# Two weight chunks at a time behind three norms of a two-layer transformer kernel

## The chip, the core and the metric

The kernel runs on one core of a Trainium2 chip. The metric is the device time of one execution in microseconds, here the median of three runs. One further execution was profiled; all rows below are from it.

## What is computed

Two layers work on a latent stream of 256 tokens and a context stream of 256 tokens, 1024 channels each. Cut to what matters here:

```python
for layer in range(2):
    xn  = modulate(rmsnorm(h,  norm1_g), sh1, sc1)       # latent tokens
    xnc = modulate(rmsnorm(hc, norm1_g), csh1, csc1)     # context tokens
    z  = xn @ w_in[layer]                                # 1024 x 2304: conv, q, k, v columns
    zc = xnc @ w_in[layer]   # in layer 1 only the k and v columns (the last 256) for the context
    h  = h + g1 * (merge(conv(z), attention(z, zc)) @ w_out[layer])     # hc likewise in layer 0
    # then norm 2 and a feed-forward: SwiGLU (1024 -> 2816) in layer 0,
    # top 2 of 8 experts (1024 -> 1408) in layer 1
```

## The kernel before

Activations are kept transposed: 8 k-tiles of 128 channels on the partitions, 512 columns (256 latent tokens, then 256 context tokens). A product of f32 precision is made from three matmuls: the activations as xh + xl and the weights as wh + wl, with xh·wh, xl·wh and xh·wl added up in PSUM (`product`, L308 to L310).

**Chunks.** Weights come in chunks of 1024 x 256 (1 MiB), numbered through the kernel. SyncE loads chunk n into `raw[n % 2]` (L287) once `lo_done` says that chunk n - 2 has been split. ScalarE copies it to `wh` (`split_hi`, L275), once `gemm_done` says that the product of chunk n - 2 has ended, and VectorE subtracts to get `wl` (`split_lo`, L281). TensorE then does the chunk's 48 matmuls (8 k, two tiles of 128 outputs, three products) into the PSUM banks 2s and 2s + 1, s = n % 2. With 512 tokens a matmul has 512 columns, in layer 1 (latent tokens alone) 256; the chunk of the k and v columns has all 512 in both layers. `gemm_chunk` has k inside. `gemm_first`, used for the first chunk behind a norm, has k outside and waits at each k for that k of the normed activations; between the chunks nothing overlaps.

**Norms.** A norm squares h (`norm_sq`), sums over channels with ones on TensorE (`norm_pe`, L580), takes the root on ScalarE (L561) and the reciprocal on VectorE (L586). Then it goes through 16 units, one k of one stream of 256 tokens each, in the order k 0 latent, k 0 context, k 1 latent and so on. For a unit VectorE makes `tmp4` (L601), ScalarE writes xh (L573), and two units later VectorE writes xl (L606), which increments `xl`. Four buffers of `tmp4` turn. `gemm_first` waits for both units of a k.

**Order around the three norms.** Each engine has its own instruction stream, written out by hand, and runs it in order; a wait holds all that stands behind it. Behind the norm of layer 0, projection in, behind norm 2 of layer 0 (the up-projection), and behind the norm of layer 1, projection in, ScalarE and VectorE split the second chunk only after the norm's 16 units. Chunk j of the projection in is followed on TensorE by its share of the query and key norms (`qk_pe`: sums of squares behind chunks 2, 3 and 4, rotations behind 4, 5 and 6), on VectorE by `qk_dve` (reciprocal, scaling, rotation), on ScalarE by the eviction to z (`z_out`, L1797). In layer 1 the first three columns of the weights are 6, 7 (queries) and 8 (keys and values).

**Strips.** The modulation of layer 0's later groups is a product of the condition with w_ada, in 8 strips of 1 MiB for each of phases 1 and 2. GpSimd loads strip t into `strip_w[t % 3]` (L410), TensorE multiplies it (`strip_pe`, L419), and the load of strip t >= 3 waits until `strip_mm` is at least t - 1. `strip_mm` is 1 before strip 0 and grows by one with each strip. Strips 0 and 1 stand behind chunk 0, strips 2 and 3 behind chunk 1, 4 and 5 behind chunk 2, 6 and 7 behind chunk 3.

```python
STRIP_AT = {0: (1, 0, 2), 1: (1, 2, 4), 2: (1, 4, 6), 3: (1, 6, 8), 5: (2, 0, 3), 6: (2, 3, 6), 7: (2, 6, 8)}
...
            if t >= 3:
                pool.wait_ge(sem("strip_mm"), t - 1)
```

Of the kernel before, what the change touches and what calls it, by code (L numbers as in the profile page):

```python
# [15 lines left out]
P = 128  # L16
D = 1024
KT = D // P
SEQ, CTX = 256, 256
# [12 lines left out]
CW = 256  # L32
# [90 lines left out]
def hybrid_backbone(nc, x, c, ctx, c_ctx, w_ada, b_ada, norm1_g, norm2_g, w_in, conv_w, q_norm_g, k_norm_g,  # L123
# [5 lines left out]
    with ExitStack() as stack:  # L129
# [171 lines left out]

        def in_col(j):
            return (6, 7, 8, 0, 2, 4, 1, 3, 5)[j]

# [18 lines left out]
        def gemm_first(pe, n0, w, ready, between=None):  # L323
# [11 lines left out]
            last.then_inc(sem("gemm_done"), 1)  # L335

        def normed(layer, norm):
            return lambda k: (sem("xl"), 2 * KT * (2 * layer + norm) + 2 * k + 2)

# [214 lines left out]

        def norm_unit(key, u):
            return (u // 2, u % 2) if norm_w[key] == TOK else (u, 0)

# [5 lines left out]

        def norm_act(act, key, meanwhile=None):
            q, w = 2 * key[0] + key[1], norm_w[key]
            if key != (0, 0):
                root_act(act, key)
            if meanwhile:
                meanwhile(act)
            for u in range(KT * w // SEQ):  # L570
                k, s = norm_unit(key, u)
                act.wait_ge(sem("tn"), 2 * KT * q + u + 1)
                act.activation(x2[:, k, :] if key == (1, 1) else xh[:, k, span(s)], tmp4[:, u % 4, :], ACT.Identity,  # L573
                               bias=modc(key[0], s, 3 * key[1] + SH1, k)).then_inc(sem("xh"), 1)
# [8 lines left out]
        def root_dve(dve, key):  # L583
            q, w = 2 * key[0] + key[1], norm_w[key]
            dve.wait_ge(sem("std"), q + 1)
            dve.reciprocal(rstd[:, 0, 0:w], std[:, 0, 0:w]).then_inc(sem("rstd"), 1)  # L586

        def norm_dve(dve, key):
            q, w = 2 * key[0] + key[1], norm_w[key]
            layer, norm = key  # L590
            if key != (0, 0):
                root_dve(dve, key)
            dve.wait_ge(sem("rstd"), q + 1)
            dve.wait_ge(sem("gain_out"), mods_at[key])
            units = KT * w // SEQ
            for u in range(units + 2):
                if u < units:
                    k, s = norm_unit(key, u)
                    if u >= 4:
                        dve.wait_ge(sem("xh" if key == (1, 1) else "xl"), 2 * KT * q + u - 3)  # L600
                    dve.scalar_tensor_tensor(tmp4[:, u % 4, :], h[:, k, span(s)], gain[:, layer, norm, s, k:k + 1],  # L601
                                             rstd[:, 0, span(s)], ALU.mult, ALU.mult).then_inc(sem("tn"), 1)
                if u >= 2 and key != (1, 1):
                    k, s = norm_unit(key, u - 2)
                    dve.wait_ge(sem("xh"), 2 * KT * q + u - 1)
                    dve.scalar_tensor_tensor(xl[:, k, span(s)], tmp4[:, (u - 2) % 4, :],  # L606
                                             modc(layer, s, 3 * norm + SH1, k), xh[:, k, span(s)],
                                             ALU.add, ALU.subtract).then_inc(sem("xl"), 1)
# [19 lines left out]
        def qk_act(act, layer, c):  # L628
# [7 lines left out]
            for j in QK_SQ.get(c, ()):  # L636
                w = qk_w(layer, j)
                act.wait_ge(sem(f"z{layer}"), j // 2 + 1)
                if j >= 2:
# [956 lines left out]
        def _(sp):  # L1596
# [10 lines left out]

            n = first_chunk[0, "in"]
            load(sp, w_in_src(0, in_col(0)), n)
            for j in range(1, IN_CH):  # L1610
                load(sp, w_in_src(0, in_col(j)), n + j)
            for j in range(OUT_CH):
# [14 lines left out]
            for j in range(IN_CH):  # L1627
                load(sp, w_in_src(1, in_col(j)), n + j)
            for j in range(OUT_CH):
# [17 lines left out]
        def _(pe):  # L1647
# [21 lines left out]
            for layer in range(DEPTH):  # L1669
                w = width(layer)  # L1670
                n = first_chunk[layer, "in"]
                for j in range(IN_CH):
                    if j >= 2:
                        pe.wait_ge(sem(f"z{layer}"), j - 1)
                    if j == 0:
                        gemm_first(pe, n, w, normed(layer, 0))
                    else:
                        gemm_chunk(pe, n + j, 0, TOK if j == 2 else w)
                    qk_pe(pe, layer, j)
                    if layer == 0 and j in STRIP_AT:  # L1680
                        phase, k0, k1 = STRIP_AT[j]
                        for k in range(k0, k1):
                            strip_pe(pe, phase, k)
# [15 lines left out]
                if layer == 0:  # L1699
                    layer_1_strips(pe)  # L1700
                    for part, (c0, c1) in enumerate(PARTS):
                        n = first_chunk[0, f"up{part}"]

                        def pair(i, first):
# [5 lines left out]
                            if c0 == 0 and first:  # L1710
                                gemm_first(pe, n1, TOK, normed(0, 1))
                            else:
                                gemm_chunk(pe, n1, i, TOK)
                            if c0 or not first:
# [41 lines left out]
        def _(act):  # L1756
# [31 lines left out]
            mod_row_act(act, 0)  # L1788
            norm_act(act, (0, 0))
            for layer in range(DEPTH):  # L1790
# [9 lines left out]
                for j in range(IN_CH):  # L1800
                    split_hi(act, n + j + 1)
                    z_out(act, n + j, in_col(j), TOK if j == 2 else w)
                    qk_act(act, layer, j)
                    if layer == 0 and j in (3, 7):
                        mod_row_act(act, (j + 1) // 4)
                att_act(act, layer)
                n = first_chunk[layer, "out"]
                for j in range(OUT_CH):
# [6 lines left out]
                    if layer and j == OUT_CH - 1:  # L1815
                        m_hi(act, 0, 0, 0, 1)
                norm_sq(act, (layer, 1), KT - 2, KT)
                norm_act(act, (layer, 1), residual_act if layer else None)
                if layer == 0:
                    for part, (c0, c1) in enumerate(PARTS):  # L1820
                        n = first_chunk[0, f"up{part}"]

                        def pair(i, n0, p):

                            split_hi(act, n0 + 1, i)
                            act.wait_ge(sem("gemm_done"), n0 + 1 + 2 * i)
# [9 lines left out]
                        if part == 0:  # L1836
                            mod_row_act(act, 3)
                        pair(0, n, c0)
                        with act.Fori(0, c1 - c0 - 1) as i:
                            pair(i, n + 2, c0 + 1)  # L1840
                        n = first_chunk[0, f"down{part}"]
                        for j in range(c1 - c0):
                            split_hi(act, n + j + 1)
                    norm_sq(act, (1, 0))
                    norm_act(act, (1, 0))
                    mod_row_act(act, 4)
# [8 lines left out]
        def _(dve):  # L1855
# [16 lines left out]
            mod_out(dve, 0)  # L1872
            norm_dve(dve, (0, 0))
            for layer in range(DEPTH):
                w = width(layer)
                n = first_chunk[layer, "in"]
                for j in range(IN_CH):
                    split_lo(dve, n + j + 1)
                    qk_dve(dve, layer, j)
# [9 lines left out]
                for j in range(OUT_CH):  # L1889
# [14 lines left out]
                    if layer and j == OUT_CH - 2:  # L1904
                        m_lo(dve, 0, 0, 0, 0)
                        for k in range(KT):
                            last = dve.tensor_scalar(ada[:, 0, k * P:(k + 1) * P], ident, modc(1, 0, G2, k), None,
                                                     ALU.mult)
                        last.then_inc(sem("g2_diag"), 1)
                norm_dve(dve, (layer, 1))  # L1910
                if layer == 0:
                    for part, (c0, c1) in enumerate(PARTS):
                        n = first_chunk[0, f"up{part}"]

                        def pair(i, n0, p):
                            split_lo(dve, n0 + 1, i)
                            k = p - c0
# [14 lines left out]

                        pair(0, n, c0)
                        if part == 0:
# [8 lines left out]
                        for m in range(KT):  # L1943
# [4 lines left out]
                            for s in range(2):  # L1948
                                last = dve.scalar_tensor_tensor(h[:, m, span(s)], ps[:, m, span(s)],
                                                                modc(0, s, G2, m), h[:, m, span(s)], ALU.mult,  # L1950
                                                                ALU.add)
                            last.then_inc(sem("h_ffn"), 1)
                    norm_dve(dve, (1, 0))
            route_dve(dve)
# [58 lines left out]
```

## Time and profile before

| | us |
|---|---|
| median of three runs | 1279.01 (1278.01 to 1280.23) |
| the profiled execution, its own time | 1281.39 |
| the span in its trace | 1279.4 |
| TensorE matmuls busy | 1201.6 (94% of the span) |
| VectorE, ScalarE, GpSimd busy | 813.4, 594.0, 32.0 |
| mean granted TensorE clock | 0.976 |

All positions are microseconds from the start of the span. In the rows PE is TensorE's matmuls, PEld its weight loads, DVE VectorE, ACT ScalarE, POOL GpSimd; L601 is line 601 of the kernel; `x3` is a merged run of three instructions; in brackets stands the idle time of the engine before the row and who ended it. PEclk is the granted clock as a share of 2.4 GHz. A matmul's listed duration is longer than its distance to the next, as matmuls are pipelined.

### The profile page before, as it was taken

The page shows a single profiled execution, that of the slowest core. Times are in us where ns is not written, and L with a number is a line of the kernel's source. Part 1 is how long each engine was busy: PE and PEld are TensorE (multiplying, and loading weights), DVE is VectorE, ACT ScalarE, POOL GpSimd, SP SyncE. Part 2 cuts the span into 40 slices and gives each one's busy share as a digit, 9 for nine tenths or more (in the row PEclk, how much of TensorE's full clock was granted, in tenths as well). Part 3 has the DMA queues.
Part 4 walks back from the last instruction along what each step waited for, and adds up shares of the span by engine and source line. Part 5 has one row for each costly group of instructions (what it writes and reads, how often), then busy time and mean ns, then how long its engine had stood idle before and what let it go on. Part 6 is the DMA issues. An engine that isn't in the chain of part 4 may idle for free.

```text
span 1279.4 us, 15447 instructions
## 1 busy us (share of the span) xinstructions
PE 1201.6 (94%) x5968; PEld 968.5 (76%) x5968; DVE 813.4 (64%) x930; ACT 594.0 (46%) x674; POOL 32.0 (3%) x64
## 2 busy tenths in 40 slices
PE   4799999899999999999997999889999999999996
PEld 2477667675888888888884877778888888888884
DVE  3636457636555544233246577568888989889896
ACT  3422248624222211222215437457766776767761
POOL 0000000100100000000000000000000000000000
PEclk9799999799999999999999999889999999999999
DMA  8764610082655553332231340439989989989980
GB/s 345 261 249 160 235 33 2 30 332 66 206 188 198 196 197 99 99 98 98 99 99 37 118 142 1 160 145 331 345 326 336 375 314 340 369 313 345 364 307 36
DMA packets 95543, 255.70 MB, mean 200 GB/s; under 512 B 6335, under 2 KB 55671, under 8 KB 91383
## 3 DMA queue, kind: packets, MB, share of 16 engines
q1 hardware_dynamic: 86080, 212.77, 46.3%
q0 software_dynamic: 8064, 41.95, 8.6%
q8 instruction: 40, 0.66, 0.2%
q10 hardware_dynamic: 1334, 0.13, 0.1%
q14 instruction: 25, 0.20, 0.0%
HBM read 253.77 MB, written 1.05 MB: 199 GB/s over the span
## 4 chain that ended last, share of the span: by engine, by line
PE 85%; DVE 8%; ACT 3%; DMA 2%; issue 1%; ACTq 0%; SPq 0%; DVEq 0%
PE ps L308 24%; PE ps L310 24%; PE ps L309 23%; PE ps L766 3%; DMA raw<-in_w_in_dram 2%; PE ps L734 2%; PE ps L1211 1%; PE ps L751 1%; PE ps L580 1%; PE ps L419 1%; DVE tmp L601 1%; DVE wl L281 1%; DVE xl L606 1%; DVE mwl L1195 1%; PE ps L1249 1%
## 5 line engine op out<-in xcount | busy, mean ns | idle before, releaser
L1195 DVE TENSOR_TENSOR mwl<-mraw,mwh 128x2816 fp32r<-128x2816 f32 (+1 forms) x96 | 294.4, 3087 | 33.2 <-ACT mwh L1188 33.0
L308 PE MATMUL ps<-xh,wh 128*128 128x512 f32 (+1 forms) x768 | 288.1, 375 | 19.2 <-DVE xl L606 7.9
L309 PE MATMUL ps<-xl,wh 128*128 128x512 f32 (+1 forms) x768 | 282.2, 367 | 0.0
L310 PE MATMUL ps<-xh,wl 128*128 128x512 f32 (+1 forms) x768 | 282.0, 367 | 0.0
L1188 ACT ACTIVATE mwh<-mraw 128x2816 fp32r<-128x2816 f32 (+1 forms) x96 | 245.9, 2561 | 72.7 <-PE ps L310 71.8
L281 DVE TENSOR_TENSOR wl<-raw,wh 128x2048 fp32r<-128x2048 f32 x59 | 135.2, 2291 | 194.4 <-ACT wh L275 194.2
L308 PEld LDWEIGHTS ps<-xh,wh 128*128 128x128 f32 x768 | 147.8, 192 | 56.3 <-issue 17.2
L275 ACT ACTIVATE wh<-raw 128x2048 fp32r<-128x2048 f32 x59 | 112.6, 1908 | 123.6 <-PE ps L310 91.3
L310 PEld LDWEIGHTS ps<-xh,wl 128*128 128x128 f32 x768 | 147.7, 192 | 23.4
L309 PEld LDWEIGHTS ps<-xl,wh 128*128 128x128 f32 x768 | 147.9, 193 | 22.9 <-issue 0.7
L308 PE MATMUL ps<-mwh,xg_h 128*128 128x512 f32 (+1 forms) x384 | 144.9, 377 | 1.6 <-DVE hg L1438 1.6
L310 PE MATMUL ps<-mwh,xg_l 128*128 128x512 f32 (+1 forms) x384 | 144.0, 375 | 0.0
L309 PE MATMUL ps<-mwl,xg_h 128*128 128x512 f32 (+1 forms) x384 | 143.6, 374 | 0.0
L308 PEld LDWEIGHTS ps<-mwh,xg_h 128*128 128x128 f32 x384 | 72.2, 188 | 13.8 <-issue 1.9
L309 PEld LDWEIGHTS ps<-mwl,xg_h 128*128 128x128 f32 x384 | 72.1, 188 | 11.5
L310 PEld LDWEIGHTS ps<-mwh,xg_l 128*128 128x128 f32 x384 | 72.0, 187 | 10.5
L308 PE MATMUL ps<-mwh,ht_h 128*128 128x512 f32 x176 | 68.9, 391 | 4.0 <-DVE mwl L1195 4.0
L1797 ACT ACTIVATE z<-ps 128x1024 f32<-128x1024 f32 (+1 forms) x18 | 15.0, 833 | 119.5 <-PE ps L310 119.5
L309 PE MATMUL ps<-mwl,ht_h 128*128 128x512 f32 x176 | 68.6, 390 | 0.0
L310 PE MATMUL ps<-mwh,ht_l 128*128 128x512 f32 x176 | 68.6, 390 | 0.0
L308 PE MATMUL ps<-hid_h,wh 128*128 128x512 f32 x176 | 68.5, 389 | 0.0
L309 PE MATMUL ps<-hid_l,wh 128*128 128x512 f32 x176 | 68.5, 389 | 0.0
(232 smaller groups left out, 1425.6 us busy)
## 6 DMA issues: line engine op xcount, KB each, us to landing
mraw<-in_moe_w_dram SPq DMA_DIRECT2D x128, 704.0 KB, 6.5
raw<-in_ffn_w_dram SPq DMA_DIRECT2D x33, 1024.0 KB, 5.3
mraw<-in_moe_w_dram SPq DMA_DIRECT2D x24, 1024.0 KB, 6.3
mraw<-in_moe_w_dram SPq DMA_DIRECT2D x40, 512.0 KB, 7.6
strip_w<-in_w_ada_dram POOLq DMA_DIRECT2D x19, 1024.0 KB, 7.1
raw<-in_w_in_dram SPq DMA_DIRECT2D x18, 1024.0 KB, 5.4
ada<-in_w_ada_dram POOLq DMA_DIRECT2D x32, 512.0 KB, 5.4
raw<-in_w_out_dram SPq DMA_DIRECT2D x8, 1024.0 KB, 6.1
```

Source lines behind the costliest of these rows:

```text
L275: act.activation(wh[:, s, :], raw[:, s, :], ACT.Copy).then_inc(sem("hi_done"), 1)
L281: dve.tensor_tensor(wl[:, s, :], raw[:, s, :], wh[:, s, :], ALU.subtract).then_inc(sem("lo_done"), 1)
L308: pe.matmul(out_ap, lh, rh, start=first, stop=False)
L309: pe.matmul(out_ap, lh, rl, start=False, stop=False)
L310: return pe.matmul(out_ap, ll, rh, start=False, stop=last)
L419: last = pe.matmul(ps[32 * b:32 * b + 32, STRIP_BANK, :], cs_wide[:, k, :], strip_w[:, t % 3, b * 512:(b + 1) * 512], start=k == 0, stop=k ...
L580: pe.matmul(ps[:, norm_bank(key), 0:w], ones, tmp[:, k % 2, 0:w], start=k == 0, stop=k == KT - 1).then_inc(sem("sq_used"), 1)
L734: last = pe.matmul(ps[:, score_bank(u + r), 0:(k1 - k0) * P], z[rows, 12 + hd // 2, b * P:(b + 1) * P], kd[rows, hd // (HEADS // N_KV), k0 ...
L766: last = pe.matmul(ps[:, 4, (v % 2) * HD:(v % 2 + 1) * HD], pt[:, v % 2, i * P:(i + 1) * P], vtok[:, k0 + i, g * HD:(g + 1) * HD], start=i ...
L1188: act.activation(mwh[:, c % 3, 0:n], mraw[:, m_slot(c), 0:n], ACT.Copy).then_inc(sem("mhi"), 1)
L1195: dve.tensor_tensor(mwl[:, m_slot(c), 0:n], mraw[:, m_slot(c), 0:n], mwh[:, c % 3, 0:n], ALU.subtract).then_inc(sem("mlo"), 1)
L1797: act.activation(z[:, 2 * col:2 * col + 2, 0:w], ps[:, b:b + 2, 0:w], ACT.Copy).then_inc(sem(f"z{layer}"), 1)
```

## The change

`gemm_pair` takes the place of `gemm_first` and of the `gemm_chunk` of the second chunk behind the three norms. It has k outside and does the first chunk at k and the second at k - LAG, with LAG 3 in layer 0 and 4 in layer 1. For this the second chunk is split earlier: inside the first norm, ahead of its unit 6; ahead of the root and the reciprocal in the two others. In layer 0, with `continue` at chunk 0, the strips 0 to 3 all stand behind the pair.

The norm of layer 1 takes its eight latent units first and the context units then (`norm_unit`); the reciprocal is taken of the 256 latent columns first and of the 256 others between unit 7 and unit 8. As the context is normed later, the chunk with the key and value columns (8) moves from third to fourth in layer 1 (`in_col`, `KV_AT`), TensorE waits for the whole norm ahead of it, and so does the first square of the queries.

```diff
-        def in_col(j):
-            return (6, 7, 8, 0, 2, 4, 1, 3, 5)[j]
+        def in_col(layer, j):
+            return ((6, 7, 8, 0, 2, 4, 1, 3, 5), (6, 7, 0, 8, 2, 4, 1, 3, 5))[layer][j]
+
+        KV_AT = (2, 3)
...
+        LAG = (3, 4)
+
+        def gemm_pair(pe, n0, w, ready, layer):
+
+            for k in range(KT + LAG[layer]):
+                for c in range(2):
+                    kk = k - (LAG[layer] if c else 0)
+                    if not 0 <= kk < KT:
+                        continue
+                    s = (n0 + c) % 2
+                    if kk == 0:
+                        pe.wait_ge(sem("lo_done"), n0 + c + 1)
+                    if c == 0:
+                        pe.wait_ge(*ready(kk))
+                    for mt in range(2):
+                        a = kk * CW + mt * P
+                        last = product(pe, (wh[:, s, a:a + P], wl[:, s, a:a + P]), (xh[:, kk, 0:w], xl[:, kk, 0:w]),
+                                       ps[:, 2 * s + mt, 0:w], kk == 0, kk == KT - 1)
+                    if kk == KT - 1:
+                        last.then_inc(sem("gemm_done"), 1)
+
         def normed(layer, norm):
+            if (layer, norm) == (1, 0):
+                return lambda k: (sem("xl"), 4 * KT + k + 1)
             return lambda k: (sem("xl"), 2 * KT * (2 * layer + norm) + 2 * k + 2)
...
         def norm_unit(key, u):
+            if key == (1, 0):
+                return u % KT, u // KT
             return (u // 2, u % 2) if norm_w[key] == TOK else (u, 0)
...
-        def norm_act(act, key, meanwhile=None):
+        def early_at(key):
+            return 6 if key == (0, 0) else None
...
+                if u == early_at(key) and early_hi is not None:
+                    split_hi(act, early_hi)
...
+            w = SEQ if key == (1, 0) else w
             dve.reciprocal(rstd[:, 0, 0:w], std[:, 0, 0:w]).then_inc(sem("rstd"), 1)
...
-            dve.wait_ge(sem("rstd"), q + 1)
+            dve.wait_ge(sem("rstd"), q + 1 + (key == (1, 1)))
...
             for u in range(units + 2):
+                if u == early_at(key) and early_lo is not None:
+                    split_lo(dve, early_lo)
+                if u == KT and key == (1, 0):
+                    dve.reciprocal(rstd[:, 0, SEQ:TOK], std[:, 0, SEQ:TOK]).then_inc(sem("rstd"), 1)
+                    dve.wait_ge(sem("rstd"), q + 2)
...
             for j in QK_SQ.get(c, ()):
                 w = qk_w(layer, j)
-                act.wait_ge(sem(f"z{layer}"), j // 2 + 1)
+                if j == 0:
+                    act.wait_ge(sem("xl"), 2 * KT * (2 * layer + 1))
+                act.wait_ge(sem(f"z{layer}"), KV_AT[layer] + 1 if j == QK - 1 else j // 2 + 1)
...
                     if j == 0:
-                        gemm_first(pe, n, w, normed(layer, 0))
-                    else:
-                        gemm_chunk(pe, n + j, 0, TOK if j == 2 else w)
+                        gemm_pair(pe, n, w, normed(layer, 0), layer)
+                        continue
+                    if j == KV_AT[layer]:
+                        pe.wait_ge(sem("xl"), 2 * KT * (2 * layer + 1))
+                    if j >= 2:
+                        gemm_chunk(pe, n + j, 0, TOK if j == KV_AT[layer] else w)
+                    if j == 1:
+                        qk_pe(pe, layer, 0)
                     qk_pe(pe, layer, j)
                     if layer == 0 and j in STRIP_AT:
                         phase, k0, k1 = STRIP_AT[j]
+                        k0 = 0 if j == 1 else k0
                         for k in range(k0, k1):
                             strip_pe(pe, phase, k)
...
-                                gemm_first(pe, n1, TOK, normed(0, 1))
-                            else:
-                                gemm_chunk(pe, n1, i, TOK)
+                                gemm_pair(pe, n1, TOK, normed(0, 1), 0)
+                                return
+                            gemm_chunk(pe, n1, i, TOK)
...
-            norm_act(act, (0, 0))
+            norm_act(act, (0, 0), early_hi=1)
...
                 for j in range(IN_CH):
-                    split_hi(act, n + j + 1)
-                    z_out(act, n + j, in_col(j), TOK if j == 2 else w)
+                    if j:
+                        split_hi(act, n + j + 1)
+                    z_out(act, n + j, in_col(layer, j), TOK if j == KV_AT[layer] else w)
...
                 norm_sq(act, (layer, 1), KT - 2, KT)
+                if layer == 0:
+                    split_hi(act, n + OUT_CH + 1)
                 norm_act(act, (layer, 1), residual_act if layer else None)
...
+                        def pair(i, n0, p, start=False):
+
+                            if not start:
+                                split_hi(act, n0 + 1, i)
...
-                        pair(0, n, c0)
+                        pair(0, n, c0, part == 0)
...
                     norm_sq(act, (1, 0))
+                    split_hi(act, first_chunk[1, "in"] + 1)
                     norm_act(act, (1, 0))
...
-            norm_dve(dve, (0, 0))
+            norm_dve(dve, (0, 0), early_lo=1)
...
-                    split_lo(dve, n + j + 1)
+                    if j:
+                        split_lo(dve, n + j + 1)
...
+                if layer == 0:
+                    split_lo(dve, n + OUT_CH + 1)
                 norm_dve(dve, (layer, 1))
...
+                    split_lo(dve, first_chunk[1, "in"] + 1)
                     norm_dve(dve, (1, 0))
```

## Rows read from the trace of the kernel before

**Rows 1.** Table of stretches; us, then busy us and count of each engine
```profile
core 0: us, PE busy (x) PEld busy (x) DVE busy (x) ACT busy (x) POOL busy (x), PEclk, DMA share, GB/s
...
44.58:58.50 13.92, 13.92 (x48) 10.96 (x48) 12.44 (x27) 7.91 (x13) 0.00 (x0) 0.78 0.43 161
58.50:73.36 14.86, 14.86 (x81) 9.77 (x81) 2.29 (x1) 4.57 (x5) 1.51 (x3) 1.00 0.79 284
305.70:318.00 12.30, 12.28 (x52) 8.53 (x48) 10.55 (x27) 9.04 (x15) 1.05 (x2) 1.00 0.26 85
318.00:319.80 1.80, 0.00 (x1) 0.00 (x1) 1.80 (x2) 1.79 (x3) 0.00 (x0) 1.00 0.00 0
319.80:332.75 12.95, 12.95 (x52) 10.59 (x53) 5.15 (x6) 1.69 (x1) 2.33 (x4) 0.87 0.91 311
684.65:695.80 11.15, 7.64 (x49) 6.18 (x48) 10.11 (x26) 7.79 (x14) 0.00 (x0) 1.00 0.01 1
695.80:698.84 3.04, 0.00 (x0) 0.00 (x0) 2.34 (x2) 2.87 (x3) 0.00 (x0) 1.00 0.00 0
698.84:706.20 7.36, 7.36 (x48) 7.36 (x49) 2.23 (x1) 0.00 (x0) 0.00 (x0) 0.77 0.88 278
717.10:740.72 23.62, 21.96 (x164) 20.42 (x162) 21.72 (x20) 12.63 (x16) 0.00 (x0) 1.00 0.29 90
```

**Rows 2.** Timeline of VectorE, first norm; start us, us, line
```profile
39.12 2.29 DVE L281 TENSOR_TENSOR wl<-raw,wh 128x2048 fp32r<-128x2048 f32 x1 [5.88 <-ACT wh L275]
...
45.94 0.48 DVE L601 SCALAR_TENSOR_TENSOR tmp<-h,gain,rstd 128x256 f32<-128x256 f32 x1
...
47.12 0.47 DVE L606 SCALAR_TENSOR_TENSOR xl<-tmp,mod,xh 128x256 fp32r<-128x256 f32 x1
```

**Rows 3.** Timeline of ScalarE, first norm and first eviction
```profile
45.65 0.51 ACT L573 ACTIVATE xh<-tmp,mod 128x256 fp32r<-128x256 f32 x1 [0.28 <-DVE tmp L601]
...
58.61 1.02 ACT L1797 ACTIVATE z<-ps 128x1024 f32<-128x1024 f32 x1 [2.72 <-PE ps L310]
```

**Rows 4.** Timeline of TensorE, strips 0 and 1 behind chunk 0
```profile
58.51 1.92 PE L419 MATMUL ps<-strip_w,cs_wide 128*32 128x512 f32 x16
```

**Rows 5.** Timeline of GpSimd, issue of the load of strip 3
```profile
59.90 0.53 POOL L410 DMA_DIRECT2D strip_w<-in_w_ada_dram  x1 [20.39 <-PE ps L419]
```

**Rows 6.** Line L410: two loads issued at 59.9 and 60.8; then all sixteen
```profile
L410 POOL DMA_DIRECT2D strip_w<-in_w_ada_dram x2: 527/527/527, 59.9 to 60.8; - x2
...
DMA to landing us min/median/max: 7.0/7.9/8.8
...
DMA to landing us min/median/max: 5.1/7.0/9.7
```

**Rows 7.** Timeline of all engines, second norm
```profile
296.13 1.15 ACT L541 ACTIVATE tmp<-h 128x512 f32<-128x512 f32 x2 [10.28 <-PE ps L580]
...
299.56 3.35 DVE L586 RECIPROCAL rstd<-std 128x512 f32<-128x512 f32 x1 [3.46 <-ACT std L561]
...
304.76 1.04 PE L437 MATMUL ps<-ada,cs_wide 128*32 128x512 f32 x8
...
304.93 0.48 DVE L606 SCALAR_TENSOR_TENSOR xl<-tmp,mod,xh 128x256 fp32r<-128x256 f32 x1
```

**Rows 8.** Timeline of ScalarE, third norm
```profile
676.60 1.28 ACT L561 ACT_TABLE_LOAD   x1
...
694.02 0.57 ACT L470 ACTIVATE mod_row<-ps 8x512 f32<-8x512 f32 x1
...
694.50 1.90 ACT L275 ACTIVATE wh<-raw 128x2048 fp32r<-128x2048 f32 x1
```

**Rows 9.** Timeline of VectorE, third norm and what follows
```profile
678.61 3.35 DVE L586 RECIPROCAL rstd<-std 128x512 f32<-128x512 f32 x1 [6.64 <-ACT std L561]
...
718.72 1.75 DVE L686 RECIPROCAL rstd<-std 128x256 f32<-128x256 f32 x1 [6.91 <-ACT std L634]
...
738.29 2.28 DVE L281 TENSOR_TENSOR wl<-raw,wh 128x2048 fp32r<-128x2048 f32 x1
```

More of the change, by code:

```diff
@@ L562, in root_act, with norm_act @@
                 sem("std"), 1)
-        def norm_act(act, key, meanwhile=None):
+        def early_at(key):
+            return 6 if key == (0, 0) else None
+        def norm_act(act, key, meanwhile=None, early_hi=None):
             q, w = 2 * key[0] + key[1], norm_w[key]
@@ L585, in root_dve, with norm_dve @@
             dve.wait_ge(sem("std"), q + 1)
+            w = SEQ if key == (1, 0) else w
             dve.reciprocal(rstd[:, 0, 0:w], std[:, 0, 0:w]).then_inc(sem("rstd"), 1)
-        def norm_dve(dve, key):
+        def norm_dve(dve, key, early_lo=None):
             q, w = 2 * key[0] + key[1], norm_w[key]
@@ L1608, in _ @@
             n = first_chunk[0, "in"]
-            load(sp, w_in_src(0, in_col(0)), n)
+            load(sp, w_in_src(0, in_col(0, 0)), n)
             for j in range(1, IN_CH):
-                load(sp, w_in_src(0, in_col(j)), n + j)
+                load(sp, w_in_src(0, in_col(0, j)), n + j)
             for j in range(OUT_CH):
@@ L1627, in _ @@
             for j in range(IN_CH):
-                load(sp, w_in_src(1, in_col(j)), n + j)
+                load(sp, w_in_src(1, in_col(1, j)), n + j)
             for j in range(OUT_CH):
@@ L1821, in _ @@
                         n = first_chunk[0, f"up{part}"]
-                        def pair(i, n0, p):
-                            split_hi(act, n0 + 1, i)
+                        def pair(i, n0, p, start=False):
+                            if not start:
+                                split_hi(act, n0 + 1, i)
                             act.wait_ge(sem("gemm_done"), n0 + 1 + 2 * i)
@@ L1913, in _, with pair @@
                         n = first_chunk[0, f"up{part}"]
-                        def pair(i, n0, p):
-                            split_lo(dve, n0 + 1, i)
+                        def pair(i, n0, p, start=False):
+                            if not start:
+                                split_lo(dve, n0 + 1, i)
                             k = p - c0
@@ L1931, in pair @@
                                 sem("hid"), 1)
-                        pair(0, n, c0)
+                        pair(0, n, c0, part == 0)
                         if part == 0:
```

## The prediction

> **What bounds the kernel now.** I read the table of stretches first, then the timelines of TensorE, VectorE, ScalarE and GpSimd around the three norms, then the row of the strip loads. The chain of waits and the busy shares of the page only say that TensorE carries nearly all of the span; what the change is worth is decided where TensorE stops, so the reader should look at three stretches and ask what its next matmul waits for.
>
> First norm (layer 0, input projection): TensorE starts chunk 0 at 44.58 and is busy in all of 13.92 us and then in all of 14.86 us, to the start of chunk 2 at 73.36 [rows 1]. There is no idle time to remove. It is slow instead of idle: the granted clock is 0.78 in the first stretch, so it spent part of it at 1.2 GHz; 13.92 x 0.78 gives 10.9 us for the 48 matmuls of 512 columns at 2.4 GHz, 0.227 us each, and 3.1 us lost to the clock.
>
> Second norm (ahead of the up-projection): the norm paces chunk 0 (12.3 us instead of 10.9), then 1.8 us without a matmul, then chunk 1 at clock 0.87, a loss of 1.7 us, to the next chunk at 332.75 [rows 1].
>
> Third norm (layer 1): matmuls have 256 columns. 7.64 of 11.15 us are busy, so 3.5 us are waits for the norm; 3.04 us are idle until chunk 1 is split; then 7.36 us at 0.77, which is 5.7 us of work and 1.7 us of clock. Later, up to chunk 6, another 1.6 us of 23.62 are idle [rows 1].
>
> **First norm, what the change does.** Two things change. The split of chunk 1 is put ahead of unit 6 of the norm, and the strips 0 to 3 of phase 1, which stood two behind chunk 0 and two behind chunk 1, now all stand behind the pair.
>
> The split: ScalarE finishes unit 5 at 45.65 + 0.51 = 46.16; the copy to wh takes 1.9 us [rows 3, 8], so it ends at 48.05. VectorE waits for it, subtracts for 2.29 us [rows 2], and starts unit 6 at about 50.35 where it started at 45.94. Everything from unit 4's xl on is 4.4 us later, so k = 2 (its second xl ended at 47.12 + 0.47) is ready at 52.0. TensorE has by then done k = 0 and 1: at the low clock a matmul takes 0.43 us (0.22 of 1 is missing from the mean of a clock that has only two levels, so 44% or 6.1 us were low; the other 7.8 us hold 34 matmuls of 0.227, which leaves 14 for 6.1 us), two steps of six are 5.1 us, to 49.7. It idles 2.4 us and starts k = 2 at 52.1 with 84 of the pair's 96 matmuls left: 84 x 0.227 = 19.1 us. The norm's pace is no limit then: unit 6's first instruction and unit 5's last one, three instructions apart, start 1.18 us apart [rows 2], so a unit of two takes 0.79 us and a k of two units 1.58, while two chunks take 2.7 us a step from k = 3. To this comes what is low of the clock behind the gap, at least 0 (it had come back by itself), at most 3.1 us as at the start; the two restarts behind 1.8 and 3.0 us idle cost 1.7 each [rows 1]. I take 2.0. The pair ends at T = 73.2, bounds 71.2 and 74.3.
>
> The strips: GpSimd has three strip buffers, and the load of strip 3 waits for strip 0 to have been multiplied. Before, that load went out at 59.90, 1.4 us after strip 0 began at 58.51, and had the 11 us of chunk 1 to land in [rows 4, 5]. Now strip 3 is wanted right behind strips 0, 1, 2, which take 3 x 0.96 us (half of 1.92) [rows 4]. The load goes out at T + 1.4 and takes 5.1 to 9.7 us to land, median 7.0, and 7.0 to 8.8 for the two issued beside a weight load as here [rows 6]. TensorE runs its matmuls in the order of its program, so chunk 2, whose split is long done, stands behind that wait. With 7.0 us: landed at T + 8.4, that is 5.6 us idle, then 0.96 us of strip 3, then a restart behind a long gap, between 1.7 and 3.1 us of clock, taken as 2.0. Chunk 2 starts, counted with its clock, at T + 11.35 = 84.55, against 73.36: 11.2 us lost. Bounds: 71.2 + 1.4 + 5.1 + 0.96 + 1.7 = 80.4, a loss of 7.0; 74.3 + 1.4 + 9.7 + 0.96 + 3.1 = 89.5, a loss of 16.1. Nothing behind it pays this back: TensorE had no idle time up to 73.36, and its waits in the rest are for engines that would be as late as it.
>
> The split of chunk 2 costs nothing: chunk 0 ends 24 matmuls (5.4 us) before T, the eviction takes 1.02, the two halves of the split 1.9 and 2.29 [rows 2, 3, 8], 5.3 with the hand-overs. If the lag were shorter, the strips would cover it.
>
> The Trainium skill (DMA: Bandwidth & Descriptors, section on the anatomy of a DMA of the GpSimd path) fits one such load alone as 2.0 us plus bytes by 436e3 per us, an estimate of 4.4 us for 1 MiB; by it the loss would be 2.6 us smaller and the sum below about +4.5. The landings in the row are all longer, and the row is used.
>
> **Second norm.** The split of the second chunk now stands behind the last two squares and ahead of the root: ScalarE's squares end at 296.13 + 1.15 = 297.3, the copy at 299.2, VectorE's subtraction at 301.45, and its reciprocal, which started at 299.56, starts 1.9 us later [rows 7]. The first k, ready at 304.93 + 0.48, is ready at 307.3. TensorE's strips of layer 1 cover it to 305.73 (304.76 + 1.04 less the overlap) [rows 7], so 1.6 us are idle. Then three steps at the norm's pace of 1.58 (4.7 us) and 78 matmuls (17.7 us) end at 329.75; behind 1.6 us idle the clock probably falls as it did behind 1.8, for 1.7 us less the 0.7 us that the three paced steps have to spare: 330.75. The silu (as long as the eviction, 1.02) and the split of the third chunk fit into the 5.4 us by which chunk 0 ends first. With 0.3 us of transposes the next chunk starts at 331.05 against 332.75: 1.7 us gained. Bounds: 2.7 if the clock holds, 0.8 if nothing of it is covered and the split is 0.2 late.
>
> **Third norm.** The split ahead of the table load moves both: the load of 1.28 us starts at 678.45 instead of 676.60, and the root, 0.7 us from the load's end to the reciprocal's start, ends at 680.4. VectorE splits from 678.5 to 680.8, and its reciprocal of 256 columns takes 1.75 instead of 3.35 us [rows 8, 9]: it ends at 682.45 against 681.97 before. A k now needs one unit (0.79 us) instead of two. The first is ready four instructions of 0.4 us later, at 684.1, and TensorE, busy with the column sums to 684.65, does not notice. It does k = 0 to 3 for chunk 0 (0.71 us each, six of 0.118) in 3.1 us at the norm's pace, then both. The other half of the reciprocal stands between units 7 and 8 for 1.75 us, and with it the xl of k = 6, ready at 690.7 where TensorE wants it at 690.3: 0.4 us. The pair ends at 696.4.
>
> Then a new wait. Chunk 2 has no split yet: the norm of the context ends later, as the second unit of 8 starts at 689.8. Its last xh and the copy of the row of sums, at 694.02 before, come 2.3 us later, at 696.3; behind it stand chunk 0's eviction (0.5) and the copy to wh, to 699.1, and VectorE's half to 701.4 [rows 8, 9]. TensorE idles from 696.4 to 701.6, 5.2 us, and restarts low: 1.7 to 3.1 us. So the 3.5 + 3.0 us idle become about 0.7 + 5.2. Chunk 2 is now a narrow one and ends at 709.0 (with 1.7), sums of squares 0.9, the wide chunk 10.9, sums again: VectorE's scaling of the second pair starts at 722.4. Before, VectorE worked without a break from 718.72 to 740.5 [rows 9]; of these 21.8 us the first pair and one split (6.6 us) now lie under the wide chunk, so chunk 6's split ends at 722.4 + 15.2 = 737.6 and chunk 6 starts at 737.7 against 740.72 [rows 1]: 3.0 us gained, 1.6 with the clock at 3.1. I take 2.4; bounds 1.6 and 3.0.
>
> **Sum.** 11.2 - 1.7 - 2.4 = +7.1 us. The profiled execution took 1281.39 us around a span of 1279.4 and would take 1288.5; the runs shown have the median 1279.01, so 1286.1.
>
> **Rivals.**
> The strip waits for nothing (forecast's first half alone): if strip 3 were in its buffer, region one would cost T + 3.8 - 73.36 = 3.6 us and the sum would be -0.5, 1278.5. Against it: the issue at 59.90, after 20.39 us of waiting that strip 0's matmuls ended [rows 5]. 5 in 100.
> The short end: clock back by itself in the gap, landing in 5.1 us: +7.0 - 2.7 - 3.0 = +1.3, 1280.3. For it: the clock did come back 6 us after the start; against: the landings beside a weight load were 7.0 and more. With what lies near it, 7 in 100.
> Faster: the first norm costs nothing. It is one mechanism: the early split on a VectorE that has slack, so that the pair is not held at k = 2, and strips 0 to 3 run as 3.8 us of work that stood there before. Then only the two gains count, 4.1 us, 1274.9. It decides once the first norm costs under 1.5 us. Against it: VectorE has no slack there, 12.44 of 13.92 us busy [rows 1]. 6 in 100.
> The long end: landings of 9.7 us against three loads at once and the low clock for 3.1 us both times, +16.1 - 0.8 - 1.6 = +13.7, 1292.7; beyond +11, 10 in 100.
> The forecast, +2.6 to +11: 72 in 100.
>
> **Numbers.** A measurement of this kernel tells 0.2%, 2.6 us, from no change. Faster 0.06, same 0.11 (the strip that does not wait and most of the short end), slower 0.83. The range 1280.5 to 1291.5 leaves out the faster rival, the strip rival, and the far part of the long end. The forecast's own range is 1282 to 1290.
>
> **What the new profile would show.** A gap of about 2.4 us on TensorE at 49.7, released by VectorE's xl, with VectorE itself idle 2 us for wh. Strips 0 to 2 at about 73, a gap of 5 to 6 us that ends with a strip_w load, then strip 3 and chunk 2 at about 82 to 83. At the second norm a start at 307.3 relative to its old place and no gap between the chunks; at the third a pair that ends 11.7 us after it starts, followed by 5 us idle for wl. I am wrong if strip 3 is multiplied without a wait, if the gap at k = 2 is absent, or if chunk 2 of layer 1 starts right behind the pair.

## The result: slower by 0.6%, as the first norm loses more than the two others gain

| | median us | executions | ratio to before, 95% interval |
|---|---|---|---|
| before | 1278.9 (1278.01 to 1280.23) | 4 | |
| changed | 1286.6 (1286.26 to 1288.56) | 4 | 1.0056 (1.0044 to 1.0067) |
| changed, measured again | 1287.7 (1287.11 to 1288.1) | 6 | 1.0059 (1.0046 to 1.0073) |

The profiled execution took 1286.26 us with a span of 1284.4. Against 1281.39 and 1279.4 this is 5.0 us more, where the medians are 7.7 us apart; of the traces a single one stands for each kernel, so places within it are compared, and the size of the whole is taken from the medians. One execution of before, timed beside the parts below, took 4191 us and is left out of their ratios.

First the table of stretches of the changed kernel, to be read against [rows 1]. Columns as there.

```profile
core 0: us, PE busy (x) PEld busy (x) DVE busy (x) ACT busy (x) POOL busy (x), PEclk, DMA share, GB/s
44.47:49.60 5.13, 5.13 (x12) 3.81 (x12) 3.08 (x5) 2.82 (x3) 0.00 (x0) 0.50 1.01 396
49.60:52.00 2.40, 0.44 (x2) 0.12 (x2) 2.40 (x6) 1.02 (x2) 0.00 (x0) 0.87 0.62 174
52.00:71.40 19.40, 19.40 (x85) 15.50 (x85) 9.25 (x19) 6.92 (x10) 0.00 (x0) 1.00 0.15 51
71.40:74.20 2.80, 2.78 (x25) 0.67 (x24) 0.00 (x0) 2.70 (x4) 1.06 (x2) 1.00 0.60 166
74.20:79.52 5.32, 0.00 (x0) 0.00 (x0) 2.29 (x1) 1.16 (x1) 0.53 (x1) 0.81 1.06 401
79.52:81.47 1.95, 1.95 (x9) 0.28 (x9) 0.00 (x0) 0.00 (x0) 0.00 (x0) 0.50 1.00 418
81.47:84.40 2.93, 2.93 (x7) 2.35 (x8) 0.00 (x0) 0.00 (x0) 0.53 (x1) 0.51 0.99 394
314.90:338.99 24.09, 22.51 (x100) 17.84 (x97) 15.41 (x34) 12.06 (x20) 2.11 (x4) 1.00 0.29 93
691.27:703.20 11.93, 11.86 (x97) 11.61 (x96) 11.89 (x28) 6.77 (x14) 0.00 (x0) 1.00 0.05 17
703.20:708.10 4.90, 0.15 (x2) 0.00 (x0) 2.69 (x3) 4.90 (x7) 0.00 (x0) 0.74 0.00 0
708.10:715.91 7.81, 7.64 (x48) 7.68 (x49) 2.31 (x2) 0.52 (x1) 0.00 (x0) 0.72 0.84 269
```

Then TensorE's own rows at the first norm, one of the second and one of the third; the bracket names who ended the idle time.

```profile
44.47 0.77 PE L310 MATMUL ps<-xh,wh 128*128 128x512 f32 x1 [3.92 <-DVE xl L644]
...
51.89 0.50 PE L310 MATMUL ps<-xh,wh 128*128 128x512 f32 x1 [1.96 <-DVE xl L644]
...
71.40 2.78 PE L444 MATMUL ps<-strip_w,cs_wide 128*32 128x512 f32 x24
79.52 1.94 PE L444 MATMUL ps<-strip_w,cs_wide 128*32 128x512 f32 x8 [5.34 <-DMA strip_w<-in_w_ada_dram]
81.39 0.80 PE L310 MATMUL ps<-xh,wh 128*128 128x512 f32 x1
...
316.51 0.47 PE L310 MATMUL ps<-xh,wh 128*128 128x512 f32 x1 [1.58 <-DVE xl L644]
...
708.26 0.55 PE L310 MATMUL ps<-xh,wh 128*128 128x256 f32 x1 [4.92 <-DVE wl L281]
...
744.61 0.36 PE L310 MATMUL ps<-xh,wh 128*128 128x256 f32 x1 [1.66 <-DVE wl L281]
```

Both new waits of the first norm are there: 2 us at k = 2 for xl, and 5.34 us for the load of strip 3, followed by strip 3 (1.95 us) and the start of chunk 2 at half clock. Chunk 2, which started at 73.36 before [rows 1], starts at 81.39 here. VectorE shows the cause of the first, at the place of [rows 2]: 2.05 us of waiting and the split, between unit 5 and unit 6.

```profile
45.43 0.48 DVE L644 SCALAR_TENSOR_TENSOR xl<-tmp,mod,xh 128x256 fp32r<-128x256 f32 x1
47.96 2.29 DVE L281 TENSOR_TENSOR wl<-raw,wh 128x2048 fp32r<-128x2048 f32 x1 [2.05 <-ACT wh L275]
50.17 0.48 DVE L639 SCALAR_TENSOR_TENSOR tmp<-h,gain,rstd 128x256 f32<-128x256 f32 x1
```

GpSimd and the landing show the second, at the place of [rows 5] and [rows 6]: the load that went out 1.4 us behind strip 0's start at 58.51 goes out 1.4 us behind its start at 71.40, and 5.3 of its 6.7 us (the shortest of the three) now lie in the open.

```profile
72.79 0.53 POOL L435 DMA_DIRECT2D strip_w<-in_w_ada_dram  x1 [33.08 <-PE ps L444]
...
DMA to landing us min/median/max: 6.7/8.4/10.4
```

### The profile page after: what moved, and what is told of

It reads as the page before. It is cut to its first block, busy times and chain, and to the rows that moved or that the text cites. A ratio compares the mean times of both kernels' runs of the same rounds, so it can differ in the third digit from the quotient of the medians.

```text
span 1284.4 us, 15451 instructions
## 1 busy us (share of the span) xinstructions
PE 1201.2 (94%) x5968; PEld 968.5 (75%) x5968; DVE 813.3 (63%) x931; ACT 593.7 (46%) x674; POOL 31.8 (2%) x64
## 4 chain that ended last, share of the span: by engine, by line
PE 84%; DVE 8%; ACT 3%; DMA 3%; issue 1%; ACTq 0%; SPq 0%; DVEq 0%
PE ps L310 24%; PE ps L311 23%; PE ps L312 23%; PE ps L806 3%; DMA raw<-in_w_in_dram 2%; PE ps L774 1%; DVE wl L281 1%; PE ps L791 1%; PE ps L1251 1%; PE ps L444 1%; PE ps L612 1%; DVE tmp L639 1%; ACT wh L275 1%; DVE mwl L1235 1%; PE ps L1289 1%
## 5 line engine op out<-in xcount | busy, mean ns | idle before, releaser
L1228 ACT ACTIVATE mwh<-mraw 128x2816 fp32r<-128x2816 f32 (+1 forms) x96 | 245.9, 2561 | 72.9 <-PE ps L312 72.0
```

The source lines that it names most:

```text
L1228: act.activation(mwh[:, c % 3, 0:n], mraw[:, m_slot(c), 0:n], ACT.Copy).then_inc(sem("mhi"), 1)
```

## The experiments

All are variants of the changed kernel (two are one of the two kernels run once more). Each ratio is to executions of before that ran beside the kernel (their medians are 1278.9 to 1280.5 us), so ratios of different lines compare better than their medians. To keep the tables short, three places are compared between traces: the last pair of squares ahead of the second norm (296.13 before, `tmp<-h` on ScalarE [rows 7]), the transposes behind the second pair (332.40 before), and the first copy of the doubled keys in layer 1 (`kd`, 753.78 before). The differences between them are the shares of the first, second and third norm.

| kernel | executions | median us | ratio, 95% interval | span | first | second | third |
|---|---|---|---|---|---|---|---|
| before, again | 11 | 1280.0 | 0.9997 (0.9986 to 1.0008) | 1281.6 | -0.2 | 0.0 | 0.0 |
| changed | 4 | 1286.6 | 1.0056 (1.0044 to 1.0067) | 1284.4 | +9.1 | -2.5 | -2.7 |
| changed, again | 6 | 1287.7 | 1.0059 (1.0046 to 1.0073) | 1285.2 | +11.5 | -2.5 | -2.6 |
| first norm alone | 5 | 1293.0 | 1.0094 (1.0078 to 1.0109) | 1293.9 | +12.0 | 0.0 | 0.0 |
| second norm alone | 6 | 1276.9 | 0.9968 (0.9956 to 0.9981) | 1275.6 | -0.6 | -2.5 | -0.1 |
| third norm alone | 8 | 1277.1 | 0.9972 (0.9961 to 0.9982) | 1275.4 | -0.5 | 0.0 | -2.7 |
| strip 0 in the gap | 9 | 1276.7 | 0.9976 (0.9966 to 0.9986) | 1274.6 | +1.1 | -2.5 | -2.5 |
| no strip wait | 12 | 1280.5 | 1.0019 (1.0002 to 1.0037) | 1277.9 | +0.3 | -2.5 | -3.2 |
| second and third | 12 | 1278.1 | 0.9982 (0.9967 to 0.9996) | 1280.4 | -0.9 | -2.5 | -3.0 |
| and chunk 2 split inside | 8 | 1272.9 | 0.9946 (0.9926 to 0.9967) | 1270.9 | -1.1 | -2.5 | -4.0 |
| and chunk 3 split first | 5 | 1269.5 | 0.9917 (0.9903 to 0.9932) | 1268.7 | -0.4 | -2.5 | -7.1 |

The share of the first norm of a kernel that does not change it is -0.2 to -1.1: this is the spread of one trace. The last two kernels stand on the one above them, with one more split moved up each.

**The kernel before, once more.** No edit.

> The unchanged kernel, for a second trace of it and for what five rounds tell of two equal programs. Ratio 1.000 within 0.002. The changed kernel's trace is 5.0 us longer than the one trace of before (1284.4 against 1279.4), while the medians are 7.7 us apart. If the one trace of before happened to be long, this trace comes out at about 1277 us, and the part behind the attention of layer 1 is 1 to 2 us shorter than in the first; if not, it comes out at 1279 again.

The ratio is 0.9997. Its trace, 1281.6 us, is longer than the first one, not shorter, and the three places agree within 0.2 us; the guess that the first trace was a long one behind the attention is not borne out by it (the traces of the other kernels say more on that stretch, further down). But the eleven executions run from 1277.74 to 1283.42 us, and the mean granted clock goes along with them (0.981 and 0.973). The two profiled executions, 1281.39 and 1283.42, are both above their medians (1278.9 and 1280.0), which is why differences of spans come out smaller than those of medians.

**One norm at a time.** A table `PAIRS` selects for each of the three norms the new order or the old one, here for the first alone:

```diff
+PAIRS = {(0, 0): True, (0, 1): False, (1, 0): False}
...
-                    if j == 0:
+                    both = PAIRS[layer, 0]
+                    if j == 0 and both:
                         gemm_pair(pe, n, w, normed(layer, 0), layer)
                         continue
+                    if j == 0:
+                        gemm_first(pe, n, w, normed(layer, 0))
```

> Only the first norm's part of the change: the early split at unit 6, the pair and strips 0 to 3 behind it; the two other norms as before. Theory: the trace of the changed kernel puts all of the loss here, 9.1 us by the time the second norm starts, so this kernel is slower than the changed one: 1288 us, +9.1. Rival (the loss is spread, part of it behind the attention of layer 1): +5 to +7.

> Only the second norm's part: second chunk split ahead of the root, pair of chunks. Theory: the clock holds behind the short gap, -2.5 us: 1276.4. Rival (the clock falls as it did behind 1.8 us): -1.6.

> Only the norm of layer 1: early split, latent units first, reciprocal in halves, pair, chunk 8 fourth. Theory: -2.7 us by the attention of layer 1, 1276.2. Rival: something behind the attention gives 1 to 4 us back, so that it comes out between -1.7 and +1; the sum of the three parts would then be the 7.7 us of the medians and not the 3.9 of the places in the trace.

The first alone is 12.0 us slower (0.94% of 1280), slower than the whole change; the second alone gains 4.1 us and the third 3.6 by the timed ratios, 2.5 and 2.7 by their places. So the loss lies in the first norm, and the two others gain as forecast. The parts by ratios sum to +4.3 us against 7.2 to 7.6 for the whole; each of the three has an interval of 1.3 to 2 us on either side, about 3 together, so the gap of 3 us is at their edge and is left open. By places the second and third norm gain alone what they gain in the whole change (2.5 and 2.7 against 2.5 and 2.6 or 2.7), so neither depends on the first.

Why 12.0 here and 9.1 in the first trace of the same code? The stretches of this kernel, against the first five of the table above:

```profile
44.90:50.00 5.10, 5.00 (x12) 3.62 (x12) 3.05 (x5) 2.82 (x3) 0.00 (x0) 0.57 1.00 366
50.00:52.40 2.40, 0.09 (x1) 0.09 (x1) 2.40 (x6) 1.01 (x2) 0.00 (x0) 1.00 0.24 39
52.40:73.16 20.76, 20.76 (x84) 16.74 (x85) 9.27 (x19) 6.90 (x11) 0.00 (x0) 0.92 0.14 48
73.16:76.00 2.84, 2.78 (x25) 0.68 (x24) 0.00 (x0) 2.73 (x4) 1.06 (x2) 1.00 0.62 163
76.00:82.40 6.40, 0.00 (x0) 0.00 (x0) 2.29 (x1) 1.12 (x1) 0.53 (x1) 0.81 1.04 387
```

The clock was full just before the gap and fell behind it (0.92 of 20.76 us, 1.7 us lost); in the first trace it rose in the gap and held. And strip 3 took 7.85 us from the issue of its load at 74.55 to its first matmul at 82.40, not 6.7. The second trace of the changed kernel has 0.92 as well, a wait of 5.7 us, and 7.1 us from the issue at 74.28 to strip 3 at 81.39:

```profile
49.70:52.10 2.40, 0.17 (x2) 0.10 (x1) 2.40 (x6) 1.02 (x2) 0.00 (x0) 1.00 0.25 54
52.10:72.89 20.79, 20.79 (x85) 16.72 (x85) 9.26 (x19) 6.92 (x10) 0.00 (x0) 0.92 0.14 47
72.89:75.70 2.81, 2.78 (x25) 0.67 (x24) 0.00 (x0) 2.71 (x4) 1.06 (x2) 1.00 0.57 165
75.70:81.39 5.69, 0.00 (x0) 0.00 (x1) 2.29 (x1) 1.15 (x1) 0.53 (x1) 0.88 1.05 382
```

> The changed kernel once more, for a second trace and a narrower interval, on the chip and with the runs of before that the next kernel shares. Theory: +5 to +9 us, ratio 1.004 to 1.007, and in the second trace the first norm costs between 9 and 12 us, by whether the clock is full behind the gap at k = 2 and by how long strip 3 takes to land (6.7 and 7.8 us in two traces). Rival (the first result was a chance of few executions): under +4.

**Strip 0 in the gap.** The whole change, with strip 0 ahead of the wait for k = 2:

```diff
-        def gemm_pair(pe, n0, w, ready, layer):
+        def gemm_pair(pe, n0, w, ready, layer, gap=None):
...
+                    if c == 0 and kk == 2 and gap:
+                        gap()
...
-                        gemm_pair(pe, n, w, normed(layer, 0), layer)
+                        gemm_pair(pe, n, w, normed(layer, 0), layer, None if layer else lambda: strip_pe(pe, 1, 0))
...
-                        k0 = 0 if j == 1 else k0
+                        k0 = 1 if j == 1 else k0
```

> The whole change, with strip 0 taken by TensorE ahead of its wait for k = 2 of the first norm, strips 1 to 3 behind the pair. Theory: the gap of 2.4 us at k = 2 holds work that is due anyway, the load of strip 3 leaves some 20 us before it is wanted, and the wait of 5.3 to 6.4 us, the half clock of strip 3 (1.0) and of chunk 2 behind it (1.3 to 1.7) go: 8 to 9 us less than the changed kernel, and with the gains of the two other norms under before: 1276, ratio 0.996 to 0.998. Rival (the early split and the clock are the main price and the strip wait is small): 1282 or more.

```profile
49.79 1.06 PE L448 MATMUL ps<-strip_w,cs_wide 128*32 128x512 f32 x8
...
52.03 0.50 PE L312 MATMUL ps<-xh,wh 128*128 128x512 f32 x1 [1.18 <-DVE xl L648]
...
71.52 2.78 PE L448 MATMUL ps<-strip_w,cs_wide 128*32 128x512 f32 x24
...
87.07 1.92 PE L448 MATMUL ps<-strip_w,cs_wide 128*32 128x512 f32 x16
```

Strip 0 lies in the gap, strips 1 to 3 follow each other without a wait, and the first norm costs 1.1 us instead of 9.1 to 12.0. The kernel is 0.24% faster than before and 0.8% faster than the change: by places 8 to 11 us for the place of one strip. It is still not a gain at this norm, where the kernels that leave it unchanged stand at -0.2 to -1.1: in no trace does the pair come out ahead there, as [rows 1] show no idle time to remove.

**No strip wait, gap kept.**

```diff
-                        k0 = 0 if j == 1 else k0
+                        k0, k1 = {1: (0, 3), 2: (3, 6)}.get(j, (k0, k1))
```

> The whole change, with strips 0 to 2 behind the pair and 3 to 5 behind chunk 2, so that strip 3 has the 11 us of chunk 2 to land; the gap at k = 2 stays. Theory: 7.5 to 8.5 us under the changed kernel, about 1 us over the kernel with strip 0 in the gap, 1277 to 1278. Rival (TensorE then waits for something else at the same place, the split of chunk 2 above all): no more than 4 us under the changed kernel.

```profile
71.41 2.78 PE L446 MATMUL ps<-strip_w,cs_wide 128*32 128x512 f32 x24
...
86.95 2.78 PE L446 MATMUL ps<-strip_w,cs_wide 128*32 128x512 f32 x24
```

In its trace the first norm costs 0.3 us, so strip 3's wait and what it does to the clock is nearly the whole loss, 8.8 of 9.1 us against the first trace of the change, whose clock held at the gap as it does here (the pair ends at 71.4 in both). Nearer to the norm the share is smaller: at the sums of squares behind chunk 3, up to which all three kernels have done the same work (99.09 before, 100.69 here, 108.47 in the change), this kernel is 1.6 us late and the change 9.4, so 7.8 us are the strip's and 1.6 are left for the gap; by the second norm 1.3 of these 1.6 are gone, about as much as the spread there. But the timed gain is smaller: the median is 6 to 7 us under the change and the ratios differ by 0.37 to 0.40%, about 5 us, where 7.5 to 8.5 were expected, and 1280.5 is above the expected 1277 to 1278. The twelve executions fall into two groups, 1277.9 to 1281.1 (seven) and 1283.6 to 1287.2 (five with it at 0.969 to 0.973 of the clock). So the price of the gap alone is small where the clock holds; whether the second group comes from the gap or from the stretch behind the attention, where this trace is 3.9 us longer than that of before (529.5 against 525.6 us to the end), is open.

**Second and third norm alone.** `PAIRS` with the first norm off.

> The first norm as before, the two others changed. Theory: the gains add, by places in the two traces 3.1 + 2.6 us, by the timed ratios 4.1 + 3.6: 1273 to 1275, ratio 0.994 to 0.996. Rival (they share something, for instance the clock at the start of a stage): 1276.5, no better than one alone.

The places add up as expected (-2.5, -3.0). The whole doesn't: 0.9982, worse than either alone. The twelve executions run from 1274.26 to 1282.22, and the profiled one is the longest. Its trace shows where: TensorE at the start of the attention of layer 1, the granted clock is the last column but two.

```profile
747.28:756.28 9.00, 8.35 (x60) 6.71 (x58) 4.52 (x6) 4.87 (x5) 0.00 (x0) 1.00 0.60 195
756.28:765.28 9.00, 5.52 (x30) 3.04 (x31) 8.54 (x28) 4.33 (x13) 0.00 (x0) 0.87 0.12 41
765.28:774.28 9.00, 9.00 (x44) 7.38 (x43) 4.84 (x17) 3.89 (x12) 0.00 (x0) 0.56 0.01 3
774.28:783.28 9.00, 9.00 (x70) 7.06 (x69) 6.03 (x19) 6.90 (x22) 0.00 (x0) 1.00 0.00 0
```

In the third of these stretches the clock is 0.56, 4 us lost, where in the traces of before and of the change it is 1.00 at the same distance behind the keys' copy. In that of before:

```profile
771.78:780.78 9.00, 8.88 (x71) 7.26 (x71) 7.27 (x24) 6.05 (x20) 0.00 (x0) 1.00 0.01 3
```

From that copy to the first expert matmul it takes 111.9 us here, 107.0 before, 106.5 in the change and 108.4 in the kernel without the strip wait. The theory did not have this; the rival (1276.5, for instance by the clock at the start of a stage) is nearer in size. But its reason, that the two gains share something, is not shown: the places add up, and the next two kernels contain both gains and take 106.5 us here.

None of the kernels changes anything behind this copy. From it to the end the twelve traces take 524.7 to 526.7 us (eight, the trace of before with 525.6 among them), 528.0 and 528.1 (two, the second trace of before among them), 529.5 (no strip wait) and 533.1 (this one). So a median can differ by several us for what happens behind all three norms, and what sets the clock there is not known.

**Chunk 2 split inside the norm of layer 1.**

```diff
+        NEXT_AT = 12
...
+                if u == NEXT_AT and within:
+                    within()
...
+            def next_chunk():
+                n1 = first_chunk[1, "in"]
+                z_out(act, n1, in_col(1, 0), SEQ, 1)
+                split_hi(act, n1 + 2)
...
+                    norm_dve(dve, (1, 0), within=lambda: split_lo(dve, first_chunk[1, "in"] + 2))
```

> As the one before, and in layer 1 the eviction of chunk 0 and the split of chunk 2 are put between context units 11 and 12 of the norm, as soon as chunk 0 is done. Theory: the 4.9 us of idle TensorE ahead of chunk 2 shrink to 1.5 us and the restart at half clock may go too: 3.4 to 5 us under the kernel with the two norms alone, 1270. Rival (the wide chunk, fourth, then waits for the context's norm, which ends 4 us later): no more than 1 us.

The wait ahead of chunk 2 is down to 1.38 us, as expected, but by places only 1.0 us is gained; the medians are 5.2 us apart, but half of the executions of the previous variant are above 1278 us and its four shortest take 1274.3 to 1275.2. TensorE's rows show the next one in line:

```profile
694.51 0.36 PE L312 MATMUL ps<-xh,wh 128*128 128x256 f32 x1 [1.38 <-DVE wl L282]
...
703.60 0.47 PE L312 MATMUL ps<-xh,wh 128*128 128x512 f32 x1 [2.24 <-DVE wl L282]
```

The wide chunk waits 2.24 us, and restarts low: the clock is 0.73 over the next 6.4 us. It is the wait that the rival put there, but not for the norm: for its own split, since ScalarE, freed from the norm 4.8 us later (last xh at 697.17, against 692.39 in the previous variant), still had the row of sums, an eviction and two squares ahead of it.

**Chunk 3 split first.** ScalarE's half of that split directly behind the norm:

```diff
                     norm_act(act, (1, 0), within=next_chunk)
+                    split_hi(act, first_chunk[1, "in"] + 3)
                     mod_row_act(act, 4)
```

> First norm as before, the two others changed, chunk 2's split within the norm of layer 1, and ScalarE's half of the split of chunk 3 directly behind the norm instead of behind the row of sums, an eviction and two squares. Theory: the 2.2 us that TensorE waited ahead of the wide chunk for its split shrink to 0.7 us: 1 to 1.6 us under the kernel without it, 1271 to 1272, ratio 0.993 to 0.994. Rival (the sums of squares wait as long for the squares instead): no difference.

```profile
701.49 1.13 PE L707 MATMUL ps<-tmp,const 128*128 128x256 f32 x4 [0.30 <-ACT tmp L689]
702.73 0.47 PE L312 MATMUL ps<-xh,wh 128*128 128x512 f32 x1
...
743.72 0.60 ACT L693 ACTIVATE kd<-ps 128x512 f32<-128x512 f32 x1 [0.26 <-PE ps L712]
```

The wide chunk waits for nothing, and the sums wait 0.30 us for the squares. By places 3.1 us more are gained (the first copy of the keys starts at 743.72, against 746.16 in the previous variant), by medians 3.4, twice the 1 to 1.6 expected. Half of it, 1.6 us, stands ahead of the wide chunk: it starts 7.5 us behind chunk 2 instead of 9.1. The other 1.6 us stand behind it, as the clock is now 1.00 over its first 6.3 us; the expectation priced the wait and not the restart. With 1269.5 us, 0.9917 of before, this is the best of the kernels: the second and third part of the change, the first left out, and two splits moved up.

## Why the prediction was right in its sum, and which terms were off

1286.1 was forecast, 1286.6 and 1287.7 measured. Time and sign are right, and each wait stands in the trace where it was forecast. The clock was not: it held in the second norm, where a fall was forecast, and in one of two traces behind the gap at k = 2. Several sizes were off and in part cancelled; that the medians lie within 1.6 us of the forecast is in part luck.

- First norm, the early split: unit 6 at 50.17 (forecast 50.35), TensorE back at 51.9 (52.1). Right. The clock behind the gap was given 2.0 us; it was 0 in one trace of this code and 1.7 in two. T, the end of the pair, was 71.4, 72.9 and 73.2 against 73.2.
- Strip 3: the load out 1.4 us behind strip 0's start, as forecast; landing 7.0 forecast, 6.7, 7.1 and 7.85 found. By the fit of the Trainium skill (DMA: Bandwidth & Descriptors, Anatomy of one DMA) a load alone is an estimated 4.4 us. All three landings, with other loads beside them, are longer. Strip 3 and chunk 2 behind it ran at 0.50 and 0.51 for 4.9 us, 2.4 us lost against the 2.0 taken. The whole first norm: +9.1, +11.5 and +12.0 against +11.2.
- Second norm: start at 307.3 in the old count, found 316.51 less the 9.1 us, 307.4. The step that was mis-sized is the clock: "probably falls as it did behind 1.8" was wrong, the mean is 1.00 through the stage behind 1.58 us idle, and the gain is 2.5 us (the upper bound given was 2.7) instead of 1.7, in all of eight traces.
- Third norm: the pair was to last 11.7 us and lasted 11.93; 5.2 us idle were forecast and 4.92 found, for wl as named; the restart cost 0.28 of 7.81, 2.2 us, within 1.7 to 3.1. At 744.61 less the 6.6 us of the stages before, chunk 6 stands at 738.0 against 737.7 by the first working of the forecast and 738.3 by the gain that it took: 2.7 us gained, 2.4 taken.
- The sum by these places is +3.9 and +6.4 in the two traces against +7.1. The medians moved by 7.7 and 8.1 (1287.7 against 1279.6, the median of before beside it); the rest is not in the three norms of these traces, and the runs leave it open. The forecast stands on a first norm that one trace shows smaller, on a second norm sized too small, and on executions whose clock is not that of the trace.
- Rivals: "the strip waits for nothing" fell at 79.52; the kernel without that wait shows what it would have been, +0.3 us for the first norm, where the rival had 3.6, and 1280.5 for the whole, where it had 1278.5. The faster rival wanted a VectorE with slack; it waited 2.05 us for ScalarE, and everything behind was 4.3 us late.

## What to carry to other kernels

Where several small pieces of work are gathered behind one long one, count their buffers: with three buffers the load of the fourth piece goes out only once the first piece has been used, so that TensorE waits for most of that load, and its order puts all else behind the wait. One such piece moved back in, best into a gap that the change opened itself, was worth 8 to 11 us here; moving the pieces cost more than both improvements gained. And once a wait is removed, look for the next unsplit chunk before pricing the gain: in layer 1 moving one split gained 1.0 us by places and moving the next one 3.1 more, half of it clock.

## What was not expected of the hardware

A fall of the granted clock can cost as much as the idle time ahead of it, and it comes differently in equal executions. At the three norms, for the gaps of 1.5 to 2.5 us: behind 1.58 us it held in all eight traces with the new second norm; behind 1.8 us it fell in all four that keep the old one (0.87 over the next 13 us [rows 1]); behind 1.96 us at k = 2 it held in two; behind 2.23 and 2.41 us at the same place it fell (0.92 over the next 20.8 us), and so it did behind 2.24 us ahead of the wide chunk (0.73 over the next 6.4 us). So the length alone does not order them, as 1.8 fell and 1.96 held. Ahead of the two gaps of 1.96 us the matmuls ran at half clock (0.50 in the first trace of the change), ahead of the others at full clock; that this is the reason was not tested.

At the start of the attention of layer 1 the clock cost 4 us in one trace and nothing in the seven that take 106.5 us there. The executions of one kernel so differ by 6 to 9 us (1277.74 to 1283.42, mean clock 0.981 to 0.973; 1274.26 to 1282.22, 0.978 to 0.971; 1277.9 to 1287.2, 0.979 to 0.969), and a part worth 2.5 us is seen only by many executions or by its place in the trace.
